# Transformer block on eight cores: one low-part subtraction moved behind the post-norm product, the raw buffers of two weight chunks exchanged, the last update divided at column 640

## The edit

It has three parts. The low part of chunk 2 (F1_1a) is no longer computed ahead of the post-norm product and `rstd_diag`, but after the residual's low parts, just ahead of the low parts of chunks 3 to 5. Chunk 8 (F2_1a) goes to raw slot 5 and chunk 9 (F2_1b) to slot 2 (and so on every sixth chunk), and the load of chunk 8 is issued after `out_ready` rather than before that wait. The last update and its store are divided at column 640 instead of 512.

```diff
+OUT_PARTS = ((0, 640), (640, 1024))
-FF_RAW_SLOTS = (0, 1, 4, 3, 2, 5)
+FF_RAW_SLOTS = (0, 1, 4, 3, 5, 2)
             load(CHUNKS[FF_FIRST + 6])
-            for i in (3, 4, 5, 7, 8):
+            for i in (3, 4, 5, 7):
                 load(CHUNKS[FF_FIRST + i])
             sp.wait_ge(q["out_ready"], 1)
-            for n in CHUNKS[FF_FIRST + 9:]:
+            for n in CHUNKS[FF_FIRST + 8:]:
                 load(n)
-            for hh in range(2):
-                sp.wait_ge(q["y_ready"], hh + 1)
-                sp.dma_start(out[:, hh * HALF:(hh + 1) * HALF], x1[:, hh * HALF:(hh + 1) * HALF]).then_inc(q["y_out"], 16)
-            sp.wait_ge(q["y_out"], 32)
+            for i, (a, b) in enumerate(OUT_PARTS):
+                sp.wait_ge(q["y_ready"], i + 1)
+                sp.dma_start(out[:, a:b], x1[:, a:b]).then_inc(q["y_out"], 16)
+            sp.wait_ge(q["y_out"], 16 * len(OUT_PARTS))
...
-            low_upto(FF_FIRST + 2)
+            low_upto(FF_FIRST + 1)
             dve.wait_ge(q["late_in"], 32)
...
-            for hh in range(2):
-                cols = slice(hh * HALF, (hh + 1) * HALF)
-                dve.scalar_tensor_tensor(out=x1[:, cols], in0=relu_h[:, hh, :], scalar=stat[:, 5:6], in1=x1[:, cols],
-                                         op0=ALU.mult, op1=ALU.add).then_inc(q["y_ready"], 1)
+            for a, b in OUT_PARTS:
+                dve.scalar_tensor_tensor(out=x1[:, a:b], in0=relu_h[:].rearrange("p h n -> p (h n)")[:, a:b], scalar=stat[:, 5:6],
+                                         in1=x1[:, a:b], op0=ALU.mult, op1=ALU.add).then_inc(q["y_ready"], 1)
```

## What the kernel has to compute

```python
x = x + rmsnorm(mixed @ w_out, norm_mix_post)
hf = rmsnorm(x, norm_ffn_pre) @ w_ff1            # 1024 -> 4096
ff = jnp.square(jax.nn.relu(hf)) @ w_ff2         # 4096 -> 1024
x = x + rmsnorm(ff, norm_ffn_post)
```

## The kernel as it stood

| what | value |
|---|---|
| median of 3 runs | 279.87 us (279.52 to 280.77) |
| profiled execution | 278.24 us |
| its span, slowest core (core 5) | 276.5 us |
| spans of the 8 cores | 276.2, 273.3, 276.2, 275.5, 273.0, 276.5, 272.6, 276.4 us |
| PE busy | 253.1 us (92%) |
| DVE busy | 217.4 us (79%) |
| ACT busy | 180.3 us (65%) |
| DMA | 61.21 MB, mean 221 GB/s |
| chain that ended last | PE 42%, DMA 22%, DVE 14%, ACT 11%, POOL 7% |

### Its profile

How to read it: one execution, slowest core, us unless ns; L and a number is a source line. 1 busy time by engine, 2 the same in 40 slices (tenths; PEclk the granted TensorE clock), 3 DMA queues, 4 the chain that set the end, 5 groups by cost and what they waited for, 6 DMA issues and landing times.

```text
span 276.5 us, 3688 instructions; the slowest of 8 cores (272.6 to 276.5 us)
## 1 busy us (share of the span) xinstructions
PE 253.1 (92%) x1404; PEld 215.7 (78%) x1404; DVE 217.4 (79%) x294; ACT 180.3 (65%) x237; POOL 95.8 (35%) x75
## 2 busy tenths in 40 slices
PE   0599999999999898999999999899999999989891
PEld 0599999989889798664778778788888887868680
DVE  1389967977999999999587579987979777796833
ACT  3699608776654262058669777959878596778821
POOL 0000053793666998999634980000000000000000
PEclk9999999999999999999999999999999999999999
DMA  6999964003074245999702496849999999999202
GB/s 155 347 329 338 312 210 155 1 20 135 0 224 173 81 160 213 297 302 354 252 0 71 174 306 213 301 167 312 306 333 339 344 347 341 356 344 341 122 0 78
DMA packets 10015, 61.21 MB, mean 221 GB/s; under 512 B 1114, under 2 KB 1420, under 8 KB 3468
## 3 DMA queue, kind: packets, MB, share of 16 engines
q1 hardware_dynamic: 9996, 60.97, 65.9%
HBM read 60.44 MB, written 0.52 MB: 220 GB/s over the span
## 4 chain that ended last, share of the span: by engine, by line
PE 42%; DMA 22%; DVE 14%; ACT 11%; POOL 7%; issue 2%; DVEq 0%; SPq 0%; ACTq 0%
DMA raw<-in_F_6b 10%; DVE ring_lo L1282 7%; PE ps L395 7%; PE ps L397 6%; PE ps L396 6%; DMA raw<-in_F_3b 5%; POOL ring_lo L1147 5%; DMA w_gv<-in_GV 4%; PE ps L440 4%; ACT ring_hi L820 4%; PE ps L442 4%; PE ps L449 4%; DMA raw<-in_XT 3%; PE ps L417 3%; PE ps L544 2%
## 5 line engine op out<-in xcount | busy, mean ns | idle before, releaser
L820 ACT CAST ring_hi<-raw 128x2048 fp32r<-128x2048 f32 x30 | 56.8, 1910 | 11.2 <-DMA raw<-in_F_4b 1.8
L1282 DVE TENSOR_TENSOR ring_lo<-raw,ring_hi 128x2048 fp32r<-128x2048 f32 x21 | 47.7, 2288 | 7.9 <-ACT ring_hi L820 7.9
L1147 POOL TENSOR_TENSOR ring_lo<-raw,ring_hi 128x2048 fp32r<-128x2048 f32 x9 | 41.7, 4640 | 7.4 <-ACT ring_hi L820 6.2
L1412 DVE TENSOR_SCALAR_CACHE_REDUCE junk<-scores,key 128x1024 bf16<-128x1024 f32 x32 | 40.9, 1279 | 1.1
L1282 DVE TENSOR_TENSOR more_lo<-raw,more_hi 128x2048 fp32r<-128x2048 f32 x12 | 27.3, 2288 | 6.4 <-ACT more_hi L820 6.4
L440 PE MATMUL ps<-ring_hi,xt_hi 128*128 128x340 f32 x64 | 21.0, 333 | 9.8 <-ACT xt_hi L828 9.8
L395 PE MATMUL ps<-ring_hi,xt_hi 128*128 128x256 f32 (+1 forms) x88 | 26.4, 301 | 1.1 <-ACT ak L828 1.1
L820 ACT CAST more_hi<-raw 128x2048 fp32r<-128x2048 f32 x12 | 22.7, 1910 | 5.1 <-DMA raw<-in_F_5a 2.2
L397 PE MATMUL ps<-ring_hi,xt_lo 128*128 128x256 f32 (+1 forms) x88 | 25.7, 292 | 0.0
L396 PE MATMUL ps<-ring_lo,xt_hi 128*128 128x256 f32 (+1 forms) x88 | 25.7, 292 | 0.0
L442 PE MATMUL ps<-ring_lo,xt_hi 128*128 128x340 f32 x64 | 20.7, 329 | 0.0
(11 more groups left out here) (281 smaller groups left out, 663.4 us busy)
## 6 DMA issues: line engine op xcount, KB each, us to landing
raw<-in_XN SPq DMA_DIRECT2D x3, 1024.0 KB, 7.1
raw<-in_WO SPq DMA_DIRECT2D x3, 1024.0 KB, 6.0
raw<-in_XT SPq DMA_DIRECT2D x2, 1024.0 KB, 14.0
raw<-in_DQ SPq DMA_DIRECT2D x2, 1024.0 KB, 6.2
w_gr<-in_GR SPq DMA_DIRECT2D x2, 1024.0 KB, 8.1
w_gv<-in_GV SPq DMA_DIRECT2D x2, 1024.0 KB, 12.9
raw<-in_F_0a SPq DMA_DIRECT2D x2, 1024.0 KB, 11.9
raw<-in_F_0b SPq DMA_DIRECT2D x2, 1024.0 KB, 6.0
```

The costliest lines, as they stand in the source:

```text
L820: act.copy(split_of(n)[0], raw_of(n)).then_inc(q["w_hi"], 1)
L1147: pool.tensor_tensor(lo, raw_of(n), hi.bitcast(F32), ALU.subtract).then_inc(q["low_g"], 1)
L1282: dve.tensor_tensor(lo, raw_of(n), hi.bitcast(F32), ALU.subtract).then_inc(q["low_v"], 1)
L1412: link(dve.tensor_scalar(junk[:], scores[:], thr, None, ALU.is_ge, ALU.add, accum_out=count[:]))
```

## Timing with the edit

| what | before | after |
|---|---|---|
| median, 22 executions each | 280.10 us | 278.55 us |
| profiled execution | 278.24 us | 279.43 us |
| its span, slowest core | 276.5 us (core 5) | 277.7 us (core 0) |

What follows compares the result with a forecast made beforehand. It took DMA as the limit from about 183 us to the loads' end, with TensorE nearly full. 3.04 - 1.7 = 1.35 us from the stream plus 0.1 for the division: 279.87 - 1.45 = 278.4 us, range 277.3 to 279.9 (8 in 10).

Steps and rivals of the forecast that it cites:

- within 0.5%: Whole kernel: the time changes by no more than 0.5% either way; chance 0.43, against 0.50 for faster and 0.07 for slower.
- the early load takes one chunk, 3.04 us, off the full stretch: Weight stream: chunk 8, needing only the output projection, fills the DMA hole at 179 to 185 us; gain 3.04 us.
- the later loads lose 1.7 us: Loads of chunks 9 to 11: chunk 2's low part (2.27 us) now precedes chunk 3's, less 0.6; loss 1.7 us.
- diagonal, residual and the low parts move 0.6 us ahead: Post-norm: VectorE, freed of chunk 2's low part, starts the second product near 173.2 instead of 173.84 us; 0.6 us earlier.
- 0.1 us for the division at column 640: Kernel's end: the last store gets shorter and the one before it later; gain 0.1 us.
- the early load shortens nothing, because buffers and not bytes set the pace: Weight stream: no gain, three later issues cost 1.7 us, 281.6 us; no own chance, slower by over 0.5% got 0.07.

## Looking back

### Why the forecast total held although its terms did not

**The main cause.** The kernel became 1.34 us faster (ratio 0.9952) because the load of the ninth weight chunk was sent some 8 us earlier, into a stretch in which the DMA engines had stood nearly idle (shares of 0.14 and 0.54 in two stretches of 3 us on its slowest core). Exchanging the two raw buffers and sending that chunk early, with the rest as before, took 277.98 us against 279.73, ratio 0.9943. The exchange with the chunk still held back showed no gain: cores at full clock had a mean span of 277.0 us against 276.4 of the kernel before. That control is the weaker of the two, as the times of its slowest core (306.42 us against 306.60, 297.10 against 297.09) are those of cores at a lowered clock and decide nothing. The prediction named this mechanism, and forecast 278.4 us against 278.55 measured, in its range; the gain of 0.48% lies in the band "within 0.5%", to which it gave 0.43. That the total came out so close is in part luck, as its two large terms were both too large and of opposite sign.

**Step "the early load takes one chunk, 3.04 us, off the full stretch": right in kind, too large.** With the exchange alone the last load went out 2.0 us earlier relative to the squares of the output projection (mean of 8 cores: 70.02 us against 72.04), and the way from these squares to the last update shrank from 98.94 us to 97.61, by 1.33 us. All eight cores then stood within 0.07 us of each other, and TensorE's waits for the low part of the hidden activations, which VectorE makes behind the low part of a late weight chunk, fell from 1.8 to 0.2 us on the cores compared. The prediction said that the gain ends where TensorE's gaps are used up, and did not put that limit into the term. The limit could have been read before: the best cores of the kernel before already took 97.6 to 98.0 us for this way, the worst 99.98. The time of the slowest core could gain about the difference, 2.4 us, at most.

**Step "the later loads lose 1.7 us": right size at the issue (1.5 us: 10.19 us behind the squares instead of 8.65), too large as a price.** Moving the low part without the exchange cost 2.6 us (281.97 us against 279.73, ratio 1.0093), and 1.9 us in the mean of the cores from the squares to the last update (100.82 us against 98.94), as much as the delay of the issues (10.18 us instead of 8.28). There both chunks 8 and 9 wait, and on one core DMA stands wholly idle for three microseconds. Moved together with the exchange and the division, the price was only the difference of the ratios 0.9943 and 0.9952, 0.25 us, and the intervals overlap. In the traces it is 0.83 us in the mean of the cores (98.44 us against 97.61). The last load went out 1.48 us later than with the exchange alone (71.50 us against 70.02). With the exchange alone the stream had gained 2.0 us and the end only 1.33, so some 0.7 us of the delay could pass before TensorE felt it; that is how the 0.83 us is read here, and no run shows it apart. So the term of 3.04 us was worth 1.33 in the traces and that of 1.7 us 0.83, a difference of only 0.50; in the time of the slowest core they were worth 1.6 and 0.25, and there the errors cancelled in the difference of 1.35. Nor do the parts add up: alone they measured 1.6 us faster, 2.6 us slower and 0.6 us slower, together 1.34 us faster.

**Step "diagonal, residual and the low parts move 0.6 us ahead": the diagonal did, the rest moved by half.** The diagonal came 1.45 us after the squares instead of 2.08. The residual's high parts came 2.95 us after them instead of 3.23, because ScalarE was still rounding chunk 4 (1.88 us, ending within 0.1 us of their start). That term was read on VectorE alone; the wait that ends last had gone over to ScalarE. With the rounding moved behind, the high parts started after 2.60 us, but the time, ratio 0.9956, could not be told from that of the change. The floor of the changed kernel is lower by those 0.3 us: two of its cores took 97.30 and 97.35 us to the last update.

**Step "0.1 us for the division at column 640": wrong sign.** That division alone took 280.27 us against 279.73, ratio 1.0020 (1.0001 to 1.0038), and the end came 0.15 us later after the start of the last update (4.34 us against 4.19, mean of 8 cores). The second store was issued just as long after the start of the last update as before, since both updates together still took 1.41 us; shorter as it was, it landed no sooner. Why is open.

**The rival, "the early load shortens nothing, because buffers and not bytes set the pace", 281.6 us.** Not so: sending the chunk early shortened the way to the last update by 1.33 us, and from 220 to 240 us the kernel before kept the DMA engines busy throughout (share 1.01, 345 GB/s). Buffers do come round at nearly the same pace: on its core 5 a load was issued at 221.04 us and the next one into the same buffer, six chunks later, at 239.71, which is 3.11 us for each chunk against 3.04 of the stream. But 14.4 of these 18.67 us the load spent between issue and landing, nearly five chunks' worth of the stream. The 281.6 us lie near the 281.97 us of the moved low part alone, where the early transfer was missing.

**Why the slowest core gained more than the mean.** In the trace of the kernel before, the cores that reached the squares of the output projection first were also the quickest from there on: three that came at 171.0 to 171.1 us took 97.6 to 98.0 us to the last update, the five that came at 171.8 to 172.6 took 99.4 to 100.0. With the exchange alone even the core that came last, at 174.64, took 97.60, so that a late start and a long way no longer add up. Over the executions of that comparison the mean span of the cores fell by 0.8 us (275.3 to 274.5), that of the slowest core by 1.7 (277.9 to 276.2).

**What stays open.** In its one trace the changed kernel is 0.5 us better than before in the mean of the cores from the squares to the last update, and loses 0.2 behind it; in the time of the slowest core it is 1.34 us better. Cores reach the squares anywhere from 170.7 to 174.6 us in the traces at full clock, by work that no kernel here changes, and the slowest core is often the one that came late; what sets that spread was not looked into.

On the rate of the stream: the traces show 330 to 350 GB/s for a core over stretches of 20 us in which all cores load, and 418 to 421 GB/s in one stretch of 3 us (182 to 185 us of the kernel before) for cores 1, 4 and 6, in which cores 0, 5 and 7 moved 194 to 208. The Trainium skill, HBM Reference, section Specifications (TRN2), gives about 358 GB/s per core with both cores of a pair streaming and about 425 for one alone. The sustained rate agrees within about 8%, and the higher one in size; which cores share a memory was not tried.

On TensorE: both the kernel before and the one with the exchange alone show 92% busy on their pages of the profile, though the one waits 1.8 us and the other 0.2. The Trainium skill, Perfetto Trace Analysis, section Identifying the Most-Contended Engine, warns that matmul busy share is no good measure of the distance to the limit, because matmuls are pipelined. These two pages can't test that reason: 1.6 us are 0.6% of the span, which a share in whole per cent cannot show. By stretch the waits do show: from 240 to 260 us TensorE was busy for 18.21 of 20 us before, and for all 20 with the exchange.

### What to carry to other kernels

When a transfer stream and TensorE are both nearly full, price an earlier load by the gaps that TensorE still has, core by core, not by the length of the transfer; the spread between the fastest and slowest core over the same stage is a good reading of them. An in-order queue of loads hangs on the one buffer that comes free last: give the next load a buffer that is free sooner, before shortening the work. When an operation leaves the critical path of one engine, look which engine's work then ends last, and whose buffer its delay holds. And where the metric is the slowest core, ask whether the cores that start late are also the ones that wait most.

### What the runs showed of the hardware that was not expected

The end did not come sooner with a last store of 384 columns than with one of 512. The two stores landed 2.1 and 2.4 us after their issue when divided at 512 (core 5 of before), and 2.2 and 2.5 us when divided at 640 (core 0 of after). Their issues were only 0.52 us apart instead of 0.66. Work of the same length on VectorE (1.41 us in both cases for the two updates) thus ended in a later last byte. With 384 columns a row of the last store is 1536 bytes, and the page of the changed kernel counts 128 more packets under 2 KB (1548 against 1420); whether that is the reason was not tried.
